# Which tile writes a converted weight block back, and the order of the first tile's loads, set-up and second norm

## What was changed

Six edits, all in layer 0's first tiles or in the set-up.

- `kept_tile`: tile 1 stores 18 feed-forward blocks (22, 24, 26, 28, and of 4 to 21 those with b % 4 != 3) where it stored 6 (23, 25, 27, 29, 31, 33). Tile 0 stores the other 16 where it stored 28. A block that tile 1 stores is loaded with the conversion in tile 0 and again in tile 1.
- Conversions of layer 1's weights (`cast_next`) no longer begin in tile 1; tiles 2 to 6 issue one more each, at step 10.
- GpSimd's first loads: six mixer blocks, then the second tile's x, then the constants, in place of three blocks, constants, one block, x.
- The mask of the scan is made by two memsets of VectorE, not loaded. The set-up is in three parts: `su` as before, `sv` masks the gating weights, and `sw`, at the end of the first slot, makes the gating bias, whose load waits for the twelfth mixer block.
- The second tile's norm in the first slot: its root (`ns`) stands before the `Pu` steps, its scaling (`nh`) before `po`.
- TensorE in the second slot takes the gate projections 2 and 3 ahead of the sum of tile 0's feed-forward norm; in the common list one step F of the second slot moves from before `Pq` 2 and 3 to behind them.

```diff
--- before.py
+++ after.py
@@ -134,7 +134,6 @@
         add("Pg", 2, 3)
         add("kt", 0, 1)
         add("sp", 0)
-        add("sv", 0)
         nm("sq", 2, 3)
         add("Pv", 0)
         add("sp", 1)
@@ -151,6 +150,7 @@
         add("Pu", 2, 3)
         add("po", 0, 1, 2, 3)
         add("pn", 0, 1, 2, 3)
+        add("sw", 0)
         return out
     add("Pf", 0, 1, 2, 3)
     add("su", 0)
@@ -180,12 +180,13 @@
     nm("sq", 7)
     nm("nd")
     add("pr", 0, 1, 2, 3)
+    nm("ns")
     add("Pu", 0, 1, 2, 3)
     add("vs", 0)
+    nm("nh", *range(NC))
     add("po", 0, 1, 2, 3)
-    nm("ns")
-    nm("nh", *range(NC))
     add("vn", 0)
+    add("sw", 0)
     add("gn", 0)
     add("z", 0, 1, 2, 3)
     return out
@@ -348,9 +349,9 @@
         add("Pg", 2, 3)
         nF("nh", *range(NC))
         add("Pq", 0, 1)
-        F(1)
+        F(1 if s > 1 else 0)
         add("Pq", 2, 3)
-        F(1)
+        F(1 if s > 1 else 2)
         add("kp", 0)
         F(2)
         add("kt", 0, 1)
@@ -496,7 +497,7 @@
 def psum_uses(step):
 
     what, s = step[0], step[1]
-    if what == "sv":
+    if what == "sw":
         return [((-1, "w"), None)]
     if what == "F":
         ch = step[2]
@@ -581,7 +582,7 @@
 
 
 def kept_tile(b):
-    return 1 if b >= NCH and b % 2 else 0
+    return 1 if b in (22, 24, 26, 28) or 4 <= b < NCH and b % 4 != 3 else 0
 
 
 def ffn_unit(i):
@@ -632,7 +633,6 @@
     consts_d = din("consts", [128, 4, 128])
     sgubias_d = din("sgu_bias", [1, 512])
     sguw_d = din("sgu_wT", [128, 4, 128])
-    scanm_d = din("scan_mask", [1, T])
     wmix_d = [din("wmix%d" % l, [NBM[l], 128, WBLK]) for l in range(2)]
     wffn_d = din("wffn", [2, NBF, 128, WBLK])
     out_d = nc.dram_tensor("out", [NT, 128, NC, T], F32, kind="ExternalOutput").ap()
@@ -659,7 +659,13 @@
         late = [("Pf", 1, k) for k in range(4)] + [("Pi", 1, 0), ("Pi", 1, 1)]
         late += [("z", 0, k) for k in range(4)] + [("Pi", 1, 2), ("Pi", 1, 3)]
         second = lead + len(first_slot())
-        tensor_steps = steps[:lead] + first_slot(tensor=True) + late + [st for st in steps[second:] if st not in late]
+        later = [("Pg", 1, k) for k in (2, 3)] + [("ns", "F", 0)]
+        tensor_steps = steps[:lead] + first_slot(tensor=True) + late
+        for st in steps[second:]:
+            if st == later[-1]:
+                tensor_steps += later
+            elif st not in late and st not in later:
+                tensor_steps.append(st)
 
         ps = es.enter_context(nc.psum_tensor("ps", [128, 8, 512], F32))
         bank_full = [semaphore("bank%d_full" % i) for i in range(8)]
@@ -1506,7 +1512,7 @@
                     softmax_exp(*st[1:])
                 elif what == "rc":
                     softmax_recip(*st[1:])
-                elif what in ("xl", "xy", "st", "sa", "nd", "nh", "D", "y", "V", "dn", "ao", "ms", "ds", "sv"):
+                elif what in ("xl", "xy", "st", "sa", "nd", "nh", "D", "y", "V", "dn", "ao", "ms", "ds", "sv", "sw"):
                     pass
                 elif st[1] < NT:
                     layer0(st[1], what, st[2])
@@ -1634,8 +1640,6 @@
                 elif what == "Sc":
                     if s:
                         dve.wait_ge(*vn_s.at(s - 1, 15))
-                    else:
-                        dve.wait_ge(const_sp, 32)
                     for h in range(4):
                         dve.wait_ge(*lnf.at(s, h))
                         dve.tensor_tensor_scan(out=F3[:, h, :], data0=scanm, data1=F1[:, h, :], initial=0.0,
@@ -1832,10 +1836,12 @@
                 dve.memset(mhalf16, -0.5).then_inc(setup_dve, 1)
                 dve.wait_ge(setup_act, 1)
 
-            def setup():
-                dve.wait_ge(const_sp, 32)
+            def mask_gating():
                 dve.wait_ge(const_pool, 32)
                 tt(sguw, sguw, consts[:, 2:3, :].to_broadcast([128, 4, 128]), ALU.mult).then_inc(setup_dve, 1)
+
+            def setup():
+                dve.wait_ge(const_sp, 16)
                 u = U[-1, "w"]
                 dve.wait_ge(*u.full)
                 for g in range(4):
@@ -1845,6 +1851,9 @@
                 dve.wait_ge(*u.empty)
 
             dve.memset(onesf, 1.0)
+            i = step(dve.memset(scanm, 1.0))
+            dve.wait_ge(dve_step, i)
+            dve.memset(scanm.rearrange("p (c t) -> p c t", t=64)[:, :, 0], 0.0)
             dve.memset(onesb[:], 1.0).then_inc(setup_dve, 1)
             dve.wait_ge(const_cols, 16)
             for st in steps:
@@ -1852,6 +1861,8 @@
                 if what == "su":
                     gates()
                 elif what == "sv":
+                    mask_gating()
+                elif what == "sw":
                     setup()
                 elif what == "sa":
                     square_sum(*st[1:])
@@ -2021,21 +2032,20 @@
                                      in_=cvz[32 * f:32 * f + 32, a::4, :]).then_inc(conv_out, 16)
 
             def cast_next(p, ch):
-                if to_cast and (1 < p < NT - 1 or p == 1 and ch > 16) and ch % 2:
+                if to_cast and 1 < p < NT - 1 and (ch % 2 or ch == 10):
                     ring, dst, src, n = to_cast.pop()
                     pool.wait_ge(*U[p, "u", ch].full)
                     pool.dma_start(out=dst[:, 0:n], in_=src[:, 0:n]).then_inc(w1_cast[ring], 16)
 
             for q in range(4):
                 load_residual(0, q)
-            for i in range(3):
+            for i in range(6):
                 load(pool, "M", i)
+            for q in range(4):
+                load_norm(1, q)
             pool.dma_start(out=consts[:], in_=consts_d).then_inc(const_pool, 16)
             pool.dma_start(out=sguw, in_=sguw_d).then_inc(const_pool, 16)
-            load(pool, "M", 3)
-            for q in range(4):
-                load_norm(1, q)
-            for i in range(4, HOMES):
+            for i in range(6, HOMES):
                 load(pool, "M", i)
             for st in steps[4:]:
                 what = st[0]
@@ -2082,8 +2092,6 @@
                 else:
                     tile, b = mblocks[i]
                     n, src, dst, kept = mixer_blocks(tile)[b][0], mw(tile, b), wmixb_d[0][b], wM_kept[home_of(i)]
-                    if i == 0:
-                        sp.wait_ge(wM_cast[KEEP_AFTER], 16)
                 sp.wait_ge(*src[1])
                 sp.dma_start(out=dst[:, 0:n], in_=src[0][:, 0:n]).then_inc(kept, 16)
 
@@ -2102,9 +2110,8 @@
                 sp.dma_start(out=Mq.bitcast(I32), in_=pos_d[seq:seq + 1, j * T:(j + 1) * T].partition_broadcast(128)).then_inc(pos_in, 16)
 
             sp.dma_start(out=cols[:], in_=cols_d).then_inc(const_cols, 16)
-            sp.wait_ge(xr_in[3], 16)
+            sp.wait_ge(wM_cast[KEEP_AFTER], 16)
             sp.dma_start(out=sgubias, in_=sgubias_d.partition_broadcast(128)).then_inc(const_sp, 16)
-            sp.dma_start(out=scanm, in_=scanm_d.partition_broadcast(128)).then_inc(const_sp, 16)
             for st in steps:
                 what = st[0]
                 begun, ended = block_steps(st)
@@ -2233,7 +2240,6 @@
         "cols": cols, "consts": consts,
         "sgu_bias": f(inp["sgu_b"][0]).reshape(1, 512),
         "sgu_wT": sgu_wT,
-        "scan_mask": (np.arange(T) % 64 != 0).astype(np.float32).reshape(1, T),
         "wmix0": np.stack(wmix0), "wmix1": np.stack(wmix1),
         "wffn": np.stack(wffn).reshape(2, NBF, 128, WBLK),
     }
```

## The computation

```python
for layer in range(2):
    h = rmsnorm(x, mix_norm[layer])
    if layer == 0:
        q, f_pre, i, g, u, v = split(h @ w_in_even)          # 1024 x 3072
        a = hgrn2(q, f_pre, i, g, lower_bounds, gnorm)       # gated linear recurrence, 4 heads
        b = spatial_gating(gelu(u), gelu(v), ...)            # causal mixing in chunks of 128
        x = x + concat([a, b]) @ w_out_even                  # 1024 x 1024
    else:
        h_glu, c_q, c_kv, k_rope = split(h @ w_in_odd)
        c = conformer_conv(h_glu, ...)                       # depthwise, width 31
        d = mla(c_q, c_kv, k_rope, positions, ...)           # causal latent attention, 4 heads
        x = x + concat([c, d]) @ w_out_odd
    h = rmsnorm(x, ffn_norm[layer])
    x = x + (silu(h @ gate) * (h @ up)) @ down               # 1024 x 2816, 1024 x 2816, 2816 x 1024
return rmsnorm(x, final_norm)
```

## Where the time went without the edit

| what | before |
|---|---|
| time, three runs | 3202.65, 3259.76, 3542.67 us |
| the profiled execution's time | 3202.96 us |
| its span, slowest core (all cores) | 3201.4 us (3181.9 to 3201.4) |
| granted TensorE clock, mean of a core | 0.989 to 0.991 |
| TensorE busy | 3060.9 us (96%) |
| VectorE, ScalarE, GpSimd busy | 52%, 42%, 10% |
| chain that ended last | TensorE 67%, VectorE 10%, DMA 9%, issue 7%, ScalarE 6% |

### One profiled run, no edit

One profiled execution on the slowest core, in us unless ns is written; L12 is line 12 of the kernel. 1 busy time (PEld: TensorE's weight loads), 2 busy tenths in 40 slices (PEclk: granted clock), 3 DMA queues, 4 the chain that ended last, 5 costly groups with the idle time before them and its releaser, 6 DMA issues.

```text
span 3201.4 us, 49846 instructions; the slowest of 8 cores (3181.9 to 3201.4 us)
## 1 busy us (share of the span) xinstructions
PE 3060.9 (96%) x15861; PEld 1404.8 (44%) x15861; DVE 1648.9 (52%) x2559; ACT 1329.6 (42%) x1944; POOL 327.6 (10%) x575
## 2 busy tenths in 40 slices
PE   7898997999999999999999999999999999999998
PEld 3343443444444444444444444453444544445343
DVE  4662652636446463645454554646646456463543
ACT  4551542525345352524333444435434344443531
POOL 1011000010001001001111011110111101111000
PEclk9899998999999999999999999999999999999999
DMA  9799667687867778677566384662756638456234
GB/s 184 208 208 204 230 139 232 165 219 209 195 213 184 241 177 236 188 196 234 185 214 206 113 269 136 200 211 83 237 184 204 220 117 259 147 180 218 78 112 158
DMA packets 170201, 607.84 MB, mean 190 GB/s; under 512 B 22832, under 2 KB 23088, under 8 KB 169136
## 3 DMA queue, kind: packets, MB, share of 16 engines
q1 hardware_dynamic: 124416, 437.62, 42.6%
q0 software_dynamic: 45536, 167.02, 22.5%
HBM read 590.66 MB, written 88.34 MB: 212 GB/s over the span
## 4 chain that ended last, share of the span: by engine, by line
PE 67%; DVE 10%; DMA 9%; issue 7%; ACT 6%; DVEq 1%; POOL 0%; SPq 0%; ACTq 0%; POOLq 0%
PE ps L937 67%; DVE sb_arena L1528 4%; DMA wffnb<-sb_wF 3%; ACT sb_arena L1296 2%; ACT L1296 2%; DMA sb_wF<-wffn 1%; DVE sb_ssum L1528 1%; DMA sb_wM<-wmix 1%; DMA sb_xr<-x 1%; ACT sb_sq L1296 1%; DVE sb_hTF L1536 1%; DMA sb_wM<-wmixb 1%; DMA sb_xr<-mid 1%; DVE sb_xr L1528 1%; DVE sb_arena L1536 1%
## 5 line engine op out<-in xcount | busy, mean ns | idle before, releaser
L937 PE MATMUL ps<-sb_hTF,sb_wF 128*128 128x512 bf16 x5632 | 1245.0, 379 | 24.1 <-ACT sb_gb L1296 9.8
L937 PEld LDWEIGHTS ps<-sb_hTF,sb_wF 128*128 128x128 bf16 x5632 | 542.1, 98 | 684.0 <-issue 50.4
L937 PE MATMUL ps<-sb_act,sb_wF 128*128 128x512 bf16 x2816 | 636.3, 380 | 20.6 <-DMA sb_wF<-wffn 10.0
L1528 DVE TENSOR_TENSOR sb_act<-sb_gb,ps 128x512 bf16<-128x512 bf16 x352 | 241.0, 686 | 575.9 <-PE ps L937 384.7
L1296 ACT ACTIVATE sb_arena<-ps 128x512 bf16<-128x512 f32 (+4 forms) x584 | 389.3, 707 | 351.0 <-PE ps L937 326.0
L937 PE MATMUL ps<-sb_hTm,sb_wM 128*128 128x512 bf16 x1840 | 417.7, 385 | 17.2 <-ACT sb_arena L1296 6.1
L1528 DVE TENSOR_TENSOR sb_arena<-sb_arena 128x512 f32<-128x512 f32 (+12 forms) x430 | 359.2, 852 | 133.0 <-ACT sb_arena L1296 102.5
L937 PEld LDWEIGHTS ps<-sb_act,sb_wF 128*128 128x128 bf16 x2816 | 265.6, 98 | 352.3 <-issue 50.6
L1296 ACT ACTIVATE sb_gb<-ps 128x512 bf16<-128x512 f32 x352 | 206.7, 595 | 468.4 <-PE ps L937 461.0
L1296 ACT ACT_TABLE_LOAD x164 | 210.4, 1283 | 421.0 <-PE ps L937 408.6
L1528 DVE TENSOR_TENSOR sb_xr<-ps,sb_xr 128x512 f32<-128x512 f32 x240 | 163.3, 688 | 362.8 <-PE ps L937 343.5
(11 more groups left out here) (101 smaller groups left out, 1775.1 us busy)
## 6 DMA issues: line engine op xcount, KB each, us to landing
sb_wF<-wffnb SPq DMA_DIRECT2D x446, 512.0 KB, 4.4
sb_wM<-wmixb SPq DMA_DIRECT2D x275, 512.0 KB, 5.8
sb_wF<-wffnb SPq DMA_DIRECT2D x58, 384.0 KB, 3.5
sb_xn<-mid POOLq DMA_DIRECT2D x36, 512.0 KB, 15.3
sb_wF<-wffn POOLq DMA_DIRECT2D x34, 512.0 KB, 11.8
sb_xr<-x POOLq DMA_DIRECT2D x32, 512.0 KB, 11.5
mid<-sb_xr POOLq DMA_DIRECT2D x32, 512.0 KB, 5.5
wffnb<-sb_wF SPq DMA_DIRECT2D x30, 512.0 KB, 10.5
```

The costliest lines, as they stand in the source:

```text
L937: return pe.matmul(out, lhsT=lhsT, rhs=rhs, start=st, stop=sp, skip_group_check=True)
L1528: return dve.tensor_tensor(out=out, in0=in0, in1=in1, op=op)
```

## A guess before measuring

TensorE was taken to bound the kernel, busy 3060.9 of 3201.4 us. Terms 9 + 17 - 6 + 4 + 4 + 3 = 31 us off 3203 gave about 3172; it predicted 3174 us, 3148 to 3200 for 8 in 10.

## On the chip

The edit saved 1.0% of the run time.

| | before | after |
|---|---|---|
| median of the runs | 3205.03 us (5 runs) | 3178.46 us (5 runs) |
| lowest | 3202.65 us | 3172.18 us |
| ratio | | 0.9899, 95% interval 0.9878 to 0.992 |
| spans of the profiled execution's cores | 3181.9 to 3201.4 us | 3155.6 to 3176.9 us |

The change takes 1% off, 26.6 us by the medians and 32 us by the ratio (3205 x 0.0101).

A forecast was written before the change was run, and what follows sets the result against it.

The forecast's parts named there:

- main term: Tile 1's feed-forward: last stored down block now the seventh of twelve, five plain reloads follow; 17 of 21.1 us taken back.
- Tile 0: Tile 0's feed-forward, 215 to 330 us: 16 stores instead of 28; 9 of 14.5 us waiting on converting loads taken back.
- The new waits in tile 1: Tile 1: 18 instead of 6 blocks read in float32 and stored, fourteen in gate and up; 6 us lost.
- The rival of the forecast: Tile 1's gate and up waits grow to 35 us, mixer loads come late; 3215 us, no separate chance given.
- The later tiles: The cast added to later tiles runs where TensorE hardly waits; cost 0.
- the first 600 us alone: The change acts only there, so the sum is made of TensorE's gaps in that stretch.
- The start: Three edits at the start: 4 us, 4 us and 3 us gained.
- the query weights ahead of the second tile's x: Start: query weights come before the second tile's x, against part of a 7.0 us wait; 4 us gained.
- the second norm's earlier root: Start: root taken before the gating outputs, against 3.3 us and the slow pacing behind it; 4 us gained.
- two gate projections in place of a wait: Start: two gate projections fill the 3.6 us wait on the split sum; 3 us gained.

## Looking back

### Why the prediction was right, and where it was wrong

**The total.** A gain of 29 us was forecast and 3174 us with 3148 to 3200; the kernel took 3178.46 us, 26.6 us less by the medians, with a ratio of 0.9899 (0.9878 to 0.992). It was right as a total, and its main term held. Three other terms were wrong, and they nearly cancelled.

**The main cause, as forecast: no store behind tile 1's seventh down block.** SyncE's queue issues a store, waits for it, issues the refill, and only then comes to the next tile's mixer weights. With a store behind the last down block TensorE stood 12.1 us before the output projection. The new choice of stored blocks, put alone into the kernel before, took 12.5 us off that stage (mean over the cores) and gave a ratio of 0.9952; changing the down blocks alone gave 12.4 us there (cores 0 to 3) and 0.9949, though tile 0 then stores 30 blocks where the kernel before stores 28; with the old choice put back into the kernel after, the wait was back with 12.2 us. With the down blocks changed alone, tile 1's down steps also became 3.7 us shorter (cores 0 to 3), little more than chance between two executions. The forecast took back 17 of 21.1 us of waits for this order of the stores; 12.4 us are sure and 16.1 us were measured in all. How many blocks a tile stores in all does not matter for the wait: it is gone with 18 stores in tile 1 and with four. Both of those have four stores among the down blocks where the kernel before has six, and a kernel with six stores that end early was not tried.

**Tile 0, as forecast.** 9 us of a 14.5 us wait on converting loads were to come back, as tile 0 stores 16 blocks for 28; 7.3 us did (5.0 up to the down steps and 2.3 over them), with 7.7 us when only the stored blocks were changed.

**The new waits in tile 1: a term of the right kind, too small.** 6 us were set against the gain for 18 converting loads and stores in place of 6, in the gate and up part. The new choice alone made that part 1.3 us longer and the down steps behind it 6.5 us longer, where the order of the down blocks alone had not made them longer. The kernel with the new choice alone and the one with the down blocks changed alone differ only in the 14 gate and up blocks that tile 1 stores, and on cores 0 to 3 these cost some 10.8 us in tile 1, 9.7 of them in the down steps, and gave some 8.2 us in tile 0. So moving the gate and up stores to tile 1 brought nothing by itself. That the ring of five buffers carries the delay on to the steps behind it is the likely reason; no run isolates it. The rival of the forecast, waits of 35 us in the gate and up part and late mixer loads behind them, did not come about.

**Tile 1's conversions: a gain of 10.9 to 12.5 us that the forecast did not have.** It gave no gain to an edit that looked like housekeeping: tile 1 no longer issues conversions of layer 1's weights. Before, three of these transfers, each reading 1 MB and writing 0.5 MB, were issued from 446.1 to 460.4 us, and the store issued at 460.4 us took 19.96 us; with that edit alone it took 8.04 us, and the down steps were 10.9 us shorter. Without that edit the rest of the change has them 5.9 us longer than before, with it 6.6 us shorter: 12.5 us hang on it. The Trainium skill, DMA: Bandwidth & Descriptors, section "Queues, rings and completion order", says that each DMA engine takes turns between the queues that have work, packet by packet. The trace agrees as far as it goes: a store from SyncE's queue, whose own turn had come, took two and a half times as long with GpSimd's conversions under way. So the 6.6 us that tile 1's down steps gained in the full change look like the forecast and are not: they are what the conversions gave, less what the gate and up stores cost, with at most a few us from the order of the down stores.

**The later tiles: forecast 0, and 8.3 us were given back.** This is the step of the forecast that failed beside the conversions' gain. It had the change act on the first 600 us alone and said that TensorE hardly waits where the conversions now stand, at step 10 of later tiles. Up to tile 6's down steps the change lost 8.3 us again, on waits for reloaded weights (10.0 us on core 7, the core that lost most, where the kernel before had no such wait over the same 750 us). With the old schedule put back the loss was gone (-1.6 us) and with the extra conversion in tiles 5 and 6 only it was 0.0. TensorE's idle share was the wrong thing to look at: the DMA engines were already busy 75 to 78% of that stretch before, and 84% on core 7 after.

**The start.** 11 us were forecast for the three edits there: 4 for the query weights ahead of the second tile's x, 4 for the second norm's earlier root, 3 for two gate projections in place of a wait. 10.1 us were measured, and 10.5 to 11.6 in the three other kernels that have them. 4.6 us had come by the end of slot 0's mixing and 5.5 us behind it; on core 0 alone the first part was 8.1 us. They were not tried one by one, so the shares of the three stay open. The ratios allow it: 0.9899 over 0.9952 times 0.9979 (stores alone, conversions alone) leaves 0.9968, 10 us, with some 10 us each way by the three intervals.

**Luck in the total.** Two terms that were missing, 12.5 us gained in tile 1 and 8.3 us lost behind it, and one that was some 5 us too small nearly cancelled. That the total came out within 5 us is owed to this as much as to the terms that held.

**What stays open.** How much the moved conversions cost, and whether it is they that cost it. The three kernels that have all of them gave back 8.3, 1.1 and 1.7 us, one profiled execution each, and those with the old schedule none. The kernel that gave back 0.0 us issues over the same tiles only one conversion fewer than the full change (56, 57). Whether the 8.3 us come of the conversions' place, of the cores' standing to each other or of chance was not tried. Nor was the change tried with the 14 gate and up blocks stored in tile 0 and the conversions out of tile 1.

### What to carry to other kernels

Where one queue both stores a buffer and waits to refill it, ask what else stands behind that wait: here the last store of a stage held back the next stage's weights for 12 us, and with it moved five blocks earlier the wait was gone, whether the stage stored 4 blocks or 18. A cost of storing and converting can come a stage later than the stores: 14 blocks put off to the next tile gave 8.2 us in one tile and took 10.8 in the next, mostly behind the part where they stood. For work that is put off to "idle" tiles look at the DMA engines' share and not at TensorE's alone, and give every edit of a bundle its own term, also one that looks like housekeeping: a gain of 12.5 us and a loss of 8.3 us hid each other here (how far the loss belongs to the moved work is open).

### What the runs showed that was not expected

A 0.5 MB store landed in 6.3 to 20 us in the same stage of the same kernel. The 20 us became 8 when three conversions of another queue were taken away; what made the others differ was not tried. Cores that run the same program stood up to 15 us apart at one step (654.1 to 669.2 us at tile 2's first down step before, 623.0 to 630.8 after); 8 of the 15 us were there at slot 0's first step `po` (81.9 to 90.1 us, on the same two cores).

TensorE's granted clock fell with its idle time. In tile 1's down steps it was 0.93 with waits of 9.5 and 1.8 us (before), 0.92 with 16.6 us (stores alone) and 1.00 in the two kernels that had no wait to speak of there (conversions alone, where it was 1.8 us, and without the new stores), where the 176 matmuls took some 40 us instead of 52. All these are of core 0. A part of the stretch behind the waits ran at the lower level, 1.2 GHz: right behind an idle gap of 8.32 us a matmul took up to 631 ns, where the median was 379 ns. The rows are, for core 0 before and with the conversions alone: the stretch, its length, busy time and number of instructions of TensorE's matmuls, its weight loads, VectorE, ScalarE and GpSimd, then the granted clock, DMA share and GB/s:

```profile
459.00:511.00 52.00, 40.53 (x179) 17.38 (x178) 8.18 (x12) 0.00 (x0) 4.48 (x9) 0.93 0.81 185
```

```profile
455.00:496.00 41.00, 38.96 (x178) 17.64 (x181) 8.53 (x13) 0.00 (x0) 3.74 (x7) 1.00 0.89 209
```

TensorE's busy time itself is 1.6 us more at 0.93, so here the waits cost a little more than their length.
